# Norm sums moved into the last unit, a weight split deferred, and unused TensorE passes at three joints

**Profile.** The page is one execution under the profiler, slowest core; times in us unless marked ns, Lnnn a source line. Parts: engine busy times, 40 slices in busy tenths (PEclk is TensorE's granted clock), DMA queues, the critical chain, the costliest instruction groups (busy, mean ns, idle before and its releaser), DMA issues.

```text
span 2588.6 us, 32501 instructions
## 1 busy us (share of the span) xinstructions
PE 2494.5 (96%) x12134; PEld 1977.6 (76%) x12134; DVE 1443.4 (56%) x2237; ACT 1124.1 (43%) x1991; POOL 43.5 (2%) x28
## 2 busy tenths in 40 slices
PE   5998999999999989999999999999999999999998
PEld 2886788888776678888887777778878777777887
DVE  6778665656656644433355644454465664455445
ACT  4565434333435534333444544442354554344333
POOL 2000000000000000000000000000010000000001
PEclk8999999999999989999999999999999999999999
DMA  6435366666221112222232221222323111222233
GB/s 234 155 106 188 138 213 201 209 200 217 82 90 58 58 65 91 98 98 98 98 106 74 65 74 62 74 78 83 105 83 113 65 66 66 70 74 78 90 106 106
DMA packets 77901, 280.35 MB, mean 108 GB/s; under 512 B 8640, under 2 KB 8896, under 8 KB 77504
## 3 DMA queue, kind: packets, MB, share of 16 engines
q1 hardware_dynamic: 60624, 218.02, 24.8%
q10 hardware_dynamic: 17136, 60.37, 7.1%
HBM read 276.26 MB, written 2.10 MB: 108 GB/s over the span
## 4 chain that ended last, share of the span: by engine, by line
PE 90%; DVE 6%; ACT 2%; issue 1%; DMA 0%; ACTq 0%; SPq 0%; DVEq 0%
PE ps L220 26%; PE ps L222 25%; PE ps L221 25%; PE ps L1711 2%; PE ps L1798 2%; PE ps L1771 1%; PE ps L1614 1%; PE ps L1715 1%; PE ps L1133 1%; DVE wl L215 1%; PE ps L1671 1%; PE ps L486 1%; ACT wh L212 1%; PE ps L487 1%; PE ps L491 1%
## 5 line engine op out<-in xcount | busy, mean ns | idle before, releaser
L215 DVE TENSOR_TENSOR wl<-raw,wh 128x1024 fp32r<-128x1024 f32 x374 | 459.2, 1228 | 703.1 <-ACT wh L212 703.1
L220 PE MATMUL ps<-xh,wl 128*128 128x512 f32 x1744 | 697.7, 400 | 9.6 <-DVE wl L215 3.5
L222 PE MATMUL ps<-xh,wh 128*128 128x512 f32 x1744 | 681.6, 391 | 0.0
L221 PE MATMUL ps<-xl,wh 128*128 128x512 f32 x1744 | 681.1, 391 | 0.0
L212 ACT ACTIVATE wh<-raw 128x1024 fp32r<-128x1024 f32 x374 | 394.9, 1056 | 647.5 <-PE ps L222 619.2
L220 PE MATMUL ps<-bh,wl 128*128 128x512 f32 x1158 | 458.4, 396 | 12.7 <-DVE wl L215 6.4
L221 PE MATMUL ps<-bl,wh 128*128 128x512 f32 x1158 | 452.0, 390 | 0.0
L222 PE MATMUL ps<-bh,wh 128*128 128x512 f32 x1158 | 452.0, 390 | 0.0
L220 PEld LDWEIGHTS ps<-xh,wl 128*128 128x128 f32 x1744 | 328.2, 188 | 128.0 <-issue 46.1
L222 PEld LDWEIGHTS ps<-xh,wh 128*128 128x128 f32 x1744 | 328.3, 188 | 70.2
L221 PEld LDWEIGHTS ps<-xl,wh 128*128 128x128 f32 x1744 | 328.7, 188 | 65.6 <-issue 1.4
(11 more groups left out here) (316 smaller groups left out, 2553.5 us busy)
## 6 DMA issues: line engine op xcount, KB each, us to landing
raw<-in_w SPq DMA_DIRECT2D x388, 512.0 KB, 3.3
bA<-in_ada ACTq DMA_DIRECT2D x74, 512.0 KB, 4.6
bC<-in_ada SPq DMA_DIRECT2D x9, 512.0 KB, 10.7
bD<-in_ada ACTq DMA_DIRECT2D x8, 512.0 KB, 4.7
bS<-in_ada ACTq DMA_DIRECT2D x8, 512.0 KB, 4.8
bS<-in_attn_bias ACTq DMA_DIRECT2D x8, 512.0 KB, 3.2
bC<-in_ada ACTq DMA_DIRECT2D x6, 512.0 KB, 4.1
bD<-in_ada SPq DMA_DIRECT2D x5, 512.0 KB, 15.0
```

The lines of the kernel that those rows point to most:

```text
L215: e.tensor_tensor(wl[p][:], raw[p][:], wh[p][:].bitcast(F32), ALU.subtract)\
L220: e.matmul(out, wl[p][:, blk, 0:M], xhi, start=start, stop=False)
L221: e.matmul(out, wh[p][:, blk, 0:M], xlo, start=False, stop=False)
L222: return e.matmul(out, wh[p][:, blk, 0:M], xhi, start=False, stop=stop)
```

**Starting point.**

| what | value |
|---|---|
| median of 3 runs (lowest to highest) | 2590.78 us (2589.6 to 2591.06) |
| profiled execution: time, span | 2590.34 us, 2588.6 us |
| PE busy | 2494.5 us, 96% of the span |
| DVE busy, ACT busy | 1443.4 us (56%), 1124.1 us (43%) |
| mean granted TensorE clock | 0.984 |
| share of the chain that ended last: PE, DVE, ACT | 90%, 6%, 2% |
| granted clock, first joint (291 to 297 us, 297 to 303 us) | 0.57, 0.58 |
| granted clock, second joint (650 to 656 us, 656 to 662 us) | 0.80, 0.63 |
| granted clock, third joint (963 to 968 us, 968 to 974 us) | 0.63, 0.50 |
| granted clock, first z joint (1890 to 1896 us, 1896 to 1910 us) | 1.00, 0.99 |

**Reference program.**

```python
def rms_norm(x, g):
    xf = x.astype(jnp.float32)
    y = xf * lax.rsqrt(jnp.mean(xf * xf, axis=-1, keepdims=True) + EPS)
    return (y * g.astype(jnp.float32)).astype(x.dtype)

def modulate(x, shift, scale):
    return x * (1 + scale[:, None, :]) + shift[:, None, :]
...
        h = h + g1[:, None, :] * y
        hn = modulate(rms_norm(h, norm2_g[layer]), sh2, sc2)
        h = h + g2[:, None, :] * sqrelu_mlp(hn, mlp_w1[layer], mlp_w2[layer])
        if layer == N_A_LAYERS - 1:
            k_pad, v_pad = shared_kv(h, c_act, kv_norm_g, kv_ada_w, kv_ada_b, kv_w, k_norm_g)
```

**Patch.** Five edits, all at joints:

1. The token sums of the first seven tiles (`token_sums` of `sq(n - 2)` into bank 6) leave `rstd_of` and are issued by TensorE in the middle of the last unit ahead of the norm (`part_sums`, at the norms `M0n`, `KV`, `M1n`, at the norms of the second block's input and at the z norms).
2. The VectorE addition that closes the chain of seven squares is done at tile 6 and no longer behind the update of tile 7 (`squares_added`).
3. At `M0n`, `KV` and `M1n`, VectorE's part of the weight split of the next stage's second unit moves from ahead of the norm's small steps to behind the reciprocal (`late`).
4. At `M1n` the load of the square root's table on ScalarE moves ahead by two tiles' work.
5. At `M0n`, `KV` and `M1n`, TensorE gets 6 unused passes (512 columns, written to bank 5, read by nobody) ahead of the last sums, 4 behind them, and 7 behind the spread (`idle_passes`).

```diff
--- before.py
+++ after.py
@@ -398,24 +398,48 @@
                     need(f"{s}sp{k - 1}" if k > 1 else f"{s}sq0")
                     done(e.tensor_tensor(sq(k), sq(k), sq(k - 1), ALU.add), f"{s}sp{k}")
 
-            def rstd_of(s, n, width, sq, between=(lambda: None, lambda: None)):
+            def idle_passes(k):
+
+                def run():
+                    if pe:
+                        for _ in range(k):
+                            e.matmul(ps[5][:], bh[:, 0, 0:P], bh[:, 1, :], start=True, stop=True)
+                return run
+
+            def token_sums(src, bank):
+
+                for t in range(NT):
+                    mm = e.matmul(ps[bank][:, t:t + 1], src[:, P * t:P * t + P], ones[:, 0:1], start=True, stop=True)
+                return mm
+
+            def part_sums(s, n, sq):
+
+                def halfway(kt):
+
+                    if pe and kt == KD // 2:
+                        need(f"{s}sp{n - 2}")
+                        done(token_sums(sq(n - 2), 6), s + "part")
+                return halfway
+
+            def squares_added(s, m, n, sq):
+
+                if 2 <= m < n - 1:
+                    add_square(s, m - 1, sq)
+                if m == n - 2:
+                    add_square(s, m, sq)
+
+            def rstd_of(s, n, width, sq, between=(lambda: None, lambda: None), late=lambda: None):
 
                 root, part = sm[:, 0:NT], sm[:, NT:2 * NT]
 
-                def sums(src, bank):
-                    for t in range(NT):
-                        mm = e.matmul(ps[bank][:, t:t + 1], src[:, P * t:P * t + P], ones[:, 0:1], start=True, stop=True)
-                    return mm
                 if pe:
-                    need(f"{s}sp{n - 2}")
-                    done(sums(sq(n - 2), 6), s + "part")
                     between[0]()
                 if dve:
                     need(s + "part")
                     done(e.tensor_copy(part, ps[6][:, 0:NT]), s + "copy")
                 if pe:
                     need(f"{s}sq{n - 1}")
-                    done(sums(sq(n - 1), 7), s + "sum")
+                    done(token_sums(sq(n - 1), 7), s + "sum")
                     between[1]()
                 if dve:
                     need(s + "copy")
@@ -427,6 +451,7 @@
                 if dve:
                     need(s + "root")
                     done(e.reciprocal(root, root), s + "inv")
+                    late()
                 if pe:
                     need(s + "inv")
                     for t in range(NT):
@@ -865,6 +890,8 @@
                             need(f"Y{kt}lo")
                         if kt == 0:
                             e.wait_ge(s_bank[bk], used[bk] + m // 4 + 1)
+                        if m == KD - 1:
+                            part_sums("M0n", KD, bTk)(kt - 3)
                         mm = mm3(ps[bk][:], p, blk, bh[:, kt, :], bl[:, kt, :], kt == 0, kt == KW - 1)
                         if kt == KW - 1 and blk < UB - 1:
                             done(mm, f"Op{m}")
@@ -882,11 +909,11 @@
                                                ALU.mult, ALU.add).then_inc(s_bank[m % 4], 1)
                     if kt == KW - 1:
                         square("M0n", m, hk(m), bTk(m), lambda: e.wait_ge(s_bank[m % 4], used[m % 4] + m // 4 + 2))
-                        if 2 <= m:
-                            add_square("M0n", m - 1, bTk)
+                        squares_added("M0n", m, KD, bTk)
                 if act:
                     unit_read(u0, 0, j)
-                split(u0 + 2, 0, j)
+                if not (dve and j == KW - 1):
+                    split(u0 + 2, 0, j)
                 if j < 3:
                     rounded(8 + j)
                 for _ in range(2 if j < KD else 0):
@@ -937,7 +964,8 @@
                         elif up and i > 1:
                             unit_pe(u0, 0, i, [(bk, used, *FULL, (xh, xl))])
                         elif not up:
-                            unit_pe(u0, 0, i, [(bk, used, *FULL, (bh, bl))], before=by_tile(ev) if n == KD else None)
+                            unit_pe(u0, 0, i, [(bk, used, *FULL, (bh, bl))], before=by_tile(ev) if n == KD else
+                                    part_sums(nxt, KD, bTk) if c == N_FF - 1 and n == 2 * KD - 1 else None)
 
                         def dots():
 
@@ -983,13 +1011,12 @@
                             square(nxt, m, hk(m), bTk(m), lambda: e.wait_ge(s_bank[bk], used + 2))
                             if early:
                                 ahead(nxt, m, *early)
-                            if m >= 2:
-                                add_square(nxt, m - 1, bTk)
+                            squares_added(nxt, m, KD, bTk)
                             if early and m:
                                 ahead_low(nxt, m - 1, *early)
                             if early and m == KD - 1:
                                 ahead_low(nxt, m, *early)
-                        if not up and (dve or (act and end)):
+                        if not up and ((dve and (early or i < 2 * KD * N_FF - 1)) or (act and end)):
                             split(u0 + 2, 0, i)
                         if not end:
                             dots()
@@ -1007,7 +1034,8 @@
                 sh, sc = src_cols
                 mod_gain(s, n, sc, gain)
                 if fresh is None:
-                    rstd_of(s, KD, D, bTk)
+                    rstd_of(s, KD, D, bTk, (idle_passes(6), idle_passes(4)), lambda: split(U[0] + 1, 0, 0))
+                    idle_passes(7)()
                 normed(s, hk, KD, lambda k: gs[:, n, k:k + 1], lambda k: mod[:, sh + k:sh + k + 1], xh, xl, region,
                        (fresh or s) + "rstd")
 
@@ -1368,7 +1396,7 @@
                 if n in (2, 3):
                     after_pair(u0 + n, bk, used, "O", n % 2, bh, bl)
                 elif n > 1:
-                    unit_pe(u0, 0, n, [(bk, used, *FULL, (bh, bl))])
+                    unit_pe(u0, 0, n, [(bk, used, *FULL, (bh, bl))], before=part_sums("M1n", KD, bTk) if n == KD - 1 else None)
                 if act or dve:
                     unit_read(u0, 0, n)
                 if n < 2:
@@ -1379,14 +1407,15 @@
                     e.scalar_tensor_tensor(h[:, n, :], ps[bk][:], mod[:, 64 + n:65 + n], h[:, n, :],
                                            ALU.mult, ALU.add).then_inc(s_bank[bk], 1)
                 square("M1n", n, hk(n), bTk(n), lambda: e.wait_ge(s_bank[bk], used + 2))
+                squares_added("M1n", n, KD, bTk)
                 if n >= 2:
-                    add_square("M1n", n - 1, bTk)
-                    if dve or (act and end):
+                    if (dve and n < KD - 1) or (act and end):
                         split(u0 + 2, 0, n)
+                if n == KD - 2:
+                    root_table("M1n")
             U[0] += KD
             for q in range(4):
                 BK[q] += KD // 4
-            root_table("M1n")
             norm_mod("M1n", 4, (72, 80), v("norm2_g", 8, 8), bTk)
 
 
@@ -2284,6 +2313,8 @@
                             e.wait_ge(s_bank[x], b[x] + m // 4 + 1)
                         for kt in range(4 * part, 4 * part + 4):
                             at = Y_AT[kt]
+                            if m == KD - 1:
+                                part_sums(s + "z", KD, zsq)(kt)
                             if m == 0:
                                 need(f"{n}Yhi{kt}")
                                 need(f"{n}Ylo{kt}")
@@ -2297,8 +2328,7 @@
                     if act:
                         e.activation(bC[:, m, :], ps[bk][:], ACT.Copy).then_inc(s_bank[bk], 1)
                     square(s + "z", m, bC[:, m, :], zsq(m), lambda: e.wait_ge(s_bank[bk], used + 2))
-                    if m >= 2:
-                        add_square(s + "z", m - 1, zsq)
+                    squares_added(s + "z", m, KD, zsq)
                     if end:
                         split(u0 + 2, 0, m)
                     if m == 1:
@@ -2391,7 +2421,8 @@
                         if part:
                             mm.then_inc(s_unit, 1)
                     if m > 1:
-                        unit_pe(u0, 0, m, [(bk, used, *FULL, (xh, xl))])
+                        unit_pe(u0, 0, m, [(bk, used, *FULL, (xh, xl))],
+                                before=part_sums("L1n", KD, bDk) if l == 0 and m == KD - 1 else None)
                     if act:
                         unit_read(u0, 0, m)
                     if not end:
@@ -2409,8 +2440,7 @@
                         early = (lambda k: v("pre_g", 8 + k), bh, bl)
                         square("L1n", m, hk(m), bDk(m), lambda: need(f"{s}h{m}"))
                         ahead("L1n", m, *early)
-                        if m >= 2:
-                            add_square("L1n", m - 1, bDk)
+                        squares_added("L1n", m, KD, bDk)
                         if m:
                             ahead_low("L1n", m - 1, *early)
                         if m == KD - 1:
```

**Outcome.** New time over old: 0.9982, so close to no change.

| | before | after |
|---|---|---|
| median, us | 2591.06 (13 runs, 2589.39 to 2591.9) | 2586.18 (13 runs, 2584.53 to 2588.45) |
| profiled execution: span, mean granted clock | 2588.6 us, 0.984 | 2585.1 us, 0.987 |
| PE busy, DVE busy, ACT busy, us | 2494.5, 1443.4, 1124.1 | 2501.8, 1443.0, 1123.8 |

The kernel became 4.9 us faster, a ratio of 0.9982 with a 95% interval from 0.9975 to 0.9989.

The account below looks back on a forecast made before the run. TensorE was taken to bound the kernel. Per joint 1.0 - 0.85 + 0.4 + 1.0 + 2.3 = 3.8 us, over three joints 11.5; with 2.7 lost elsewhere, net about -8.8 us: 2582.3 us, range 2578 to 2588.

Parts of the forecast that it names:

- the way to the other side: At the joints: the clock falls all the same, moved sums and stalls outweigh the shorter chain, 2591.5 us; no own chance given.
- The chain at the joints gets shorter: At each norm_mod joint: sums leaving save 1.0 us, return as 0.85 in the last unit; deferred split and table load save 0.4.
- The clock held: At each norm_mod joint: spread takes about 1.1 instead of 2.08 us, first twelve passes behind it gain 2.3 us.
- The unused passes delay little: At each joint: 6, 4 and 7 passes make 1.4, 0.9 and 1.6 us, nearly the three waits, so little delay.
- the moved part sums cost 0.85 us each: At the two z norms: sums formerly in the shadow of ScalarE's table load now show, 0.85 us each, 1.7 in all.
- a stall of about 1 us: Input norm behind the second block's first layer: tile 6's square may come late for the last unit's middle, costing about 1 us.

**Why the forecast had the direction and not the size.**

The forecast was 2582.3 us from 2591 (range 2578 to 2588), 8.8 us faster, with 0.82 on a gain of over 0.2%. The kernel took 2586.18 us, 4.9 us faster (ratio 0.9982, interval 0.9975 to 0.9989). The direction and the range held; the gain is about half of the forecast's. It is 0.18%, so it lies on the small side of 0.2%, to which the forecast gave 0.15. (Two small slips of arithmetic change nothing: twelve passes quicker by 0.2 us are 2.4 us and not 2.3, and the way to the other side adds up to about 2592 us and not 2591.5.)

**The main cause of the gain: the unused passes hold TensorE's clock at the three joints**, the places where TensorE waits for a norm and has no product to do meanwhile. **The main cause of its small size: part sums moved into full units at the norms of the second block gave back 5.1 us**, in part as moved work and waiting (about 2.9 us) and for the rest by falls of the clock further on. The kernel before with the passes and nothing else took 2584.41 us, 6.7 us less. The whole change without the passes took 2593.35 us, 7.2 us more than with them and no faster than the kernel before. At the third joint the granted clock before was 0.50 (1.2 GHz) for the 6 us behind the norm, after waits of 1.44, 1.27 and 1.75 us with nothing but thin sums and the spread between; with the passes in those waits it was 1.00 (2.4 GHz) throughout. The spread took 1.15 us for 2.08 and a pass 0.23 us for 0.43. In the kernel without the passes the first pass of the next stage took 0.77 us again, as before, at all three joints. The Trainium skill ("TensorE: Matmul & The Clock Gate", "A second HAM failure mode: psum-queue depth-cycling") tells of another kernel, one that cycles through the PSUM banks, in which frequent short idling between groups of matmuls makes the clock go back and forth between its two levels; the traces here agree that short waits can do this, with waits of 0.9 to 1.8 us.

**Point by point.**

- *The chain at the joints gets shorter by half of the sums, the deferred split and the table load, against 0.85 us of sums inside the unit: 1.65 us over three joints.* Direction right, term too small. With the passes in both, the rest of the change at the three joints took the time from 2584.41 to 2581.07 us, 3.3 us. A part of that is clock as well: with the passes alone the granted clock still dipped to 0.94 and 0.95 in the windows around the second and the third joint, with the shorter chain it was 1.00. Without the passes, too, the shorter chain won 2.9 us at the joints by the starts of the same VectorE work in the traces.
- *The clock held: 1.0 us of spread and 2.3 us of first passes per joint, 9.9 us over three.* Mechanism right, size too large: 6.7 us by adding the passes, 7.2 by taking them away. The forecast took the third joint for all. The 1.0 us for the spread was not all the passes' doing: with the shorter chain and no passes the spread took 1.16 us at the first and the second joint and 1.49 at the third, where it had taken 2.08 at each. In the two traces the joints gave 3.3, 2.7 and 3.5 us where 3.8 each was forecast; the second, at which the clock before was not as low (0.80 and 0.63 for 0.63 and 0.50), gave least. Over the joints both terms together are 11.5 us forecast and 10.1 measured (2591.15 to 2581.07), so this was not where the forecast failed.
- *The unused passes delay little.* Right: what stayed of the three waits at the third joint was 0.21 us, none and about 0.15.
- *The way to the other side: the clock falls all the same, and the time is 2591.5 us.* It did not happen with the passes. The kernel without them shows where it leads: 2593.35 us.
- *At the z norms (the norms of the second block's output products) the moved part sums cost 0.85 us each, 1.7 in all.* Near, in part by luck. The part sums inside the unit moved what follows by 0.95 us at each, and the chain behind did not win them back: ScalarE's row of copy, square, rounding and a table load of 1.28 us sets the root's time either way. At the first z norm it is 3.77 us from the start of the copy to that of the root, before the change and after it. The Trainium skill ("ScalarE: Activation LUTs", "What ACT_TABLE_LOAD costs") puts the load at about 1283 ns, which this case's trace bears out. Putting the z norms back took 2.0 us off the whole change, but only 1.0 us off the kernel in which the input norms had been put back already (2582.03 to 2581.07). What was not foreseen: behind the first z norm the clock rose from 0.94 to 1.00, so that this place as a whole gained 0.3 us in the two traces, while behind the second z norm the clock fell.
- *At the input norm behind the first layer of the second block, a stall of about 1 us.* The stall is there, in TensorE's timeline after the change:

```profile
1941.62 1.05 PE L412 MATMUL ps<-cst,bD 128*128 128x1 f32 x8 [0.82 <-DVE bD L399]
```

  The part sums stand in the middle of the last unit, and the seven tiles' sum comes 0.82 us after TensorE is there. What follows is later by 1.0 us. But its price is 4.15 us: so much faster was the kernel with the sums of the input norms put back (2582.03 us). With the z norms put back in both kernels it is 3.1 us (2584.16 to 2581.07). The other input norm, that of the first layer, took no part in it: the two traces are as far apart ahead of it as behind it (8.97 and 8.93 us). **This is the step that failed**: a delay was counted at its own length.

**Where the rest went.** Behind this delay the clock fell for longer in the attention, some 140 us later (0.93 in a window of 50 us, for 0.97), and newly behind the second z norm, some 590 us later (0.92 in a window of 45 us, for 1.00). By the starts of the same VectorE work in the traces with and without the sums at this norm, that is 1.2 us and 2.5 us, beside the 1.0 us of the delay itself (4.7 us in these two executions, 4.15 by the medians). Neither place was changed, and neither wait there is longer. That it is the delay and not the sums is shown by the kernel that has 5 unused passes, 1.1 us, in their place: 2585.69 us, 3.7 above the one without, with the same two falls (0.93, 0.92). The kernels' runs do not overlap (up to 2582.42 us without the delay, from 2583.96 with it). Both losses together, at the z norms and at the input norm, made 5.1 us (2586.18 against 2581.07) where 2.7 was forecast.

So the forecast's account is 11.5 - 2.7 = 8.8, and the measured one 10.1 - 5.1, about the 4.9 us measured (the kernel before took 2591.15 us in the one comparison and 2591.06 in the other): 1.4 us of the gap lie in the joints, 2.4 in what is given back.

**What stays open.** Why a delay of 1 us lets the clock fall at waits that had left it alone is not settled. Those waits are of the same length in the traces with and without the fall (1.73 us in the attention; about 1.1 and 1.75 us behind the second z norm), so their length does not decide it. What differs is where in the wait the clock falls: at the attention's wait it fell 1.0 to 1.3 us ahead of the wait's end in the four kernels with this delay (the whole change, the one without the passes, the one with the z norms put back, the one with the 5 passes), and 0.3 us or less ahead of it in the other four. By what rule, no run here separates; only one place and one length of delay were tried. Nor was it tried whether passes in those waits would hold the clock there too.

**What to carry to other kernels.**

Where TensorE waits for about a microsecond several times in a row with thin work between, look at the granted clock of the stretch behind: unused passes cut to the length of each wait can be worth more than a shorter chain (6.7 us for 51 passes here, 3.3 for the shorter chain on top). Move work into a full TensorE only where its wait was the last to end; where another engine's chain sets the time either way, the moved work shows in full. And try such edits one place at a time: the shorter chain gave 3.3 us at three joints and the same move of sums cost 5.1 us at the other norms, so that the change without the latter gained twice as much (10.1 us for 4.9).

**What the runs showed of the hardware.**

- A delay of 1.1 us on TensorE (5 unused passes) cost 3.7 us: the granted clock fell for longer at one unchanged wait and newly at another, 140 and 590 us further on.
- Equal waits need not have equal effect on the clock. Behind the second z norm the waits of about 1.1 and 1.75 us left it at 1.00 in the profiled execution of four kernels (the kernel before, the one with the passes alone, the one with all sums of the second block put back, the one with those of the input norms put back) and brought the window from 2515 to 2560 us to 0.92 to 0.96 in the other four.
- The cost of a joint reaches well behind the joint: in the kernel before the change, at the third one, the low clock lasted until 974.5 us, 4.8 us behind the first product.
